# Plain fp32 units for the own-token projections, nine weight slots, a later LayerNorm and an earlier load of two vectors

**Profiler page.** The page is one execution under the profiler, slowest core; times in us unless marked ns, Lnnn a source line. Parts: engine busy times, 40 slices in busy tenths (PEclk is TensorE's granted clock), DMA queues, the critical chain, the costliest instruction groups (busy, mean ns, idle before and its releaser), DMA issues.

```text
span 1011.8 us, 10256 instructions; the slowest of 8 cores (996.4 to 1011.8 us)
## 1 busy us (share of the span) xinstructions
PE 815.0 (81%) x3927; PEld 633.3 (63%) x3927; DVE 739.4 (73%) x546; ACT 615.5 (61%) x478; POOL 152.7 (15%) x132
## 2 busy tenths in 40 slices
PE   4679998999990999999877777977767767768875
PEld 4577676797890879878655665655545545546653
DVE  3476699968760576677778988877777777777777
ACT  5256566655540574666756777666666666666666
POOL 0000001999999000000000000000000000000000
PEclk9989999999995899999999789999999999998898
DMA  9868689988771477989999999999999999999992
GB/s 286 266 202 266 250 295 333 307 282 312 265 281 67 162 268 265 314 307 300 320 318 337 344 339 337 348 339 343 340 336 344 339 345 332 345 341 336 341 359 93
DMA packets 47309, 301.04 MB, mean 298 GB/s; under 512 B 7743, under 2 KB 10175, under 8 KB 11485
## 3 DMA queue, kind: packets, MB, share of 16 engines
q1 hardware_dynamic: 46109, 299.66, 87.6%
q10 hardware_dynamic: 1152, 0.73, 0.3%
HBM read 298.66 MB, written 1.71 MB: 297 GB/s over the span
## 4 chain that ended last, share of the span: by engine, by line
PE 35%; DMA 30%; POOL 15%; DVE 8%; ACT 6%; issue 5%; ACTq 0%; POOLq 0%; SPq 0%; DVEq 0%
DMA w_raw<-in_w_up 10%; POOL tap L501 8%; POOL acc L510 7%; PE M L627 6%; DMA w_raw<-in_w_gate 6%; DMA w_raw<-in_w_down 6%; DVE w_lo L975 6%; PE M L628 6%; ACT w_hi L766 4%; DMA idx_b<-in_idx_ln_b 3%; PE M L603 3%; DMA w_raw<-in_w_o 3%; PE M L594 2%; PE M L596 2%; PE M L595 2%
## 5 line engine op out<-in xcount | busy, mean ns | idle before, releaser
L975 DVE TENSOR_TENSOR w_lo<-w_raw,w_hi 128x2048 fp32r<-128x2048 f32 (+1 forms) x277 | 637.8, 2321 | 104.7 <-ACT w_hi L766 104.0
L766 ACT ACTIVATE w_hi<-w_raw 128x2048 fp32r<-128x2048 f32 (+1 forms) x277 | 526.2, 1911 | 216.8 <-PE M L596 46.6
L501 POOL TENSOR_TENSOR tap<-u_all,conv_w_sb 128x256 f32<-128x256 f32 x62 | 80.0, 1292 | 176.6 <-DVE u_all L1122 171.7
L627 PE MATMUL M<-w_hi,h_own 128*128 128x512 f32 x224 | 93.3, 417 | 15.6 <-issue 14.5
L627 PE MATMUL PT<-w_hi,h_own 128*128 128x512 f32 x176 | 73.5, 418 | 36.2 <-DVE w_lo L975 25.4
L627 PE MATMUL S<-w_hi,h_own 128*128 128x512 f32 x176 | 73.7, 419 | 21.0 <-DVE w_lo L975 18.6
L628 PE MATMUL M<-w_lo,h_own 128*128 128x512 f32 x224 | 90.1, 402 | 0.0
L594 PE MATMUL M<-w_hi,h_hi 128*128 128x512 f32 x192 | 78.0, 406 | 4.9 <-DVE w_lo L975 3.0
L596 PE MATMUL M<-w_hi,h_lo 128*128 128x512 f32 x192 | 76.1, 396 | 0.0
L595 PE MATMUL M<-w_lo,h_hi 128*128 128x512 f32 x192 | 76.0, 396 | 0.0
L510 POOL TENSOR_TENSOR acc<-acc,tap 128x256 f32<-128x256 f32 x60 | 72.9, 1215 | 0.3
(11 more groups left out here) (203 smaller groups left out, 1072.2 us busy)
## 6 DMA issues: line engine op xcount, KB each, us to landing
w_raw<-in_w_gate SPq DMA_DIRECT2D x44, 1024.0 KB, 15.1
w_raw<-in_w_up SPq DMA_DIRECT2D x44, 1024.0 KB, 13.1
w_raw<-in_w_down SPq DMA_DIRECT2D x40, 1024.0 KB, 15.1
w_raw<-in_w_k SPq DMA_DIRECT2D x16, 1024.0 KB, 7.8
w_raw<-in_w_q SPq DMA_DIRECT2D x16, 1024.0 KB, 6.7
w_raw<-in_w_v SPq DMA_DIRECT2D x16, 1024.0 KB, 7.7
w_raw<-in_w_ga SPq DMA_DIRECT2D x16, 1024.0 KB, 6.3
w_raw<-in_w_gb SPq DMA_DIRECT2D x16, 1024.0 KB, 6.9
```

The costliest lines, as they stand in the source:

```text
L501: g.tensor_tensor(tap[:, k % 2], window, along(conv_w[:, four, k:k + 1]), ALU.mult)\
L627: mm(out[:], both, hi[:, quarter(kk)], start=start and kk == 0, stop=False)
L766: fn(w_hi[:, n % RING_HI, 0:width(n)], w_raw[:, n % RING_RAW, 0:width(n)], ACT.Copy).then_inc(hi_ready, 1)
L975: v.tensor_tensor(w_lo[:, n % RING_RAW, 0:w], w_raw[:, n % RING_RAW, 0:w], w_hi[:, n % RING_HI, 0:w].bitcast(f32), ALU.subtract).then_inc( ...
```

**Timings so far.**

- time, median of 3 runs: 1019.47 us (1016.06 to 1023.76)
- profiled execution, slowest of 8 cores: 1011.8 us span (cores 996.4 to 1011.8)
- busy: PE 815.0, PEld 633.3, DVE 739.4, ACT 615.5, POOL 152.7 us
- HBM read, mean rate: 298.66 MB, 297 GB/s over the span
- high parts (ACT, L766): 277 of 1911 ns
- low parts (DVE, L975): 277 of 2321 ns
- mean granted TensorE clock: 0.953

**Task.**

```python
h = rms_norm(x); z = h @ w_in                 # a, b, q, k, v, qi, ki, wi, ga, gb
u = a * sigmoid(b)                            # conv branch
c = silu(layer_norm(depthwise_conv(u))) @ w_conv_out
score = sum_h wi * relu(qi . layer_norm(ki))  # indexer, keeps the top keys
o = softmax(q . k over the kept keys) @ v
m = sigmoid(ga) * c + sigmoid(gb) * (o @ w_attn_out)
x1 = x + m @ w_out
h = rms_norm(x1)
y = rms_norm(x1 + (silu(h @ w_gate) * (h @ w_up)) @ w_down)
```

**Change tried.** The 228 own-token units are no longer split. Their activations are kept as plain fp32 with 64 columns (`h_own`, `m_own`, `s_own`, `o_own`, `h2_own`, `act`), the raw weights are the moving operand, and successive matmuls write to the lower and the upper 64 output partitions in turn: for the projections the two halves hold sums over even and odd blocks of the contraction and are added later as before; for w_down they hold alternate quarters of the output, so that the end of the kernel reads each quarter from PSUM directly. The last four w_down units are laid out anew, as two blocks by 1024 columns. The steps that made high and low parts of the activations go away. ScalarE and VectorE convert the 49 remaining units. The ring has nine raw slots instead of seven and three high slots instead of four. The LayerNorm is placed 44 units after the last conv unit instead of 28. The two vectors of the indexer's LayerNorm are loaded right after `vecs`, ahead of the input's statistics, instead of last of the small loads.

```diff
...
-RING_RAW, RING_HI = 7, 4
+RING_RAW, RING_HI = 9, 3
+SPLIT = ("ki", "k", "v", "conv_a", "conv_b")
...
+    split_units = [n for n, x in enumerate(chunk_of) if x[0] in SPLIT]
+    split_no = {n: m for m, n in enumerate(split_units)}
...
-    LN_AT = end["conv_a", 1] + 28
+    LN_AT = end["conv_a", 1] + 44
...
-        h_own = sb("h_own", [P, KD, 2 * T], f32r)
+        h_own = sb("h_own", [P, KD, T])
...
+            halves = (slice(0, T), slice(T, P))
...
-                hi, lo = w_hi[:, n % RING_HI, :], w_lo[:, n % RING_RAW, :]
-                pe.wait_ge(hi_ready, n + 1)
-                pe.wait_ge(lo_ready, n + 1)
+                raw = w_raw[:, n % RING_RAW, :]
+                if name in SPLIT:
+                    hi, lo = w_hi[:, split_no[n] % RING_HI, :], w_lo[:, n % RING_RAW, :]
+                    pe.wait_ge(hi_ready, split_no[n] + 1)
+                    pe.wait_ge(lo_ready, split_no[n] + 1)
+                else:
+                    pe.wait_ge(raw_full[n % RING_RAW], 16 * (n // RING_RAW + 1))
...
-                            mm(M[c][:], ident[0:T, :], x1[:, quarter(c)], start=True, stop=False)
-                start, stop = u == 0 and name != "last", u == cnt - 1 or name == "last"
+                            mm(M[c][halves[c % 2], :], ident[0:T, 0:T], x1[:, quarter(c)], start=True, stop=False)
...
-                        pe.wait_ge(act_lo, i + 1)
-                    for part in (hi, lo):
-                        for c in range(4):
-                            done = mm(M[c][:], act[:, i % 2, u, :], part[:, quarter(c)], start=False, stop=False)
+                        pe.wait_ge(act_ready, i + 1)
+                    for c in range(4):
+                        done = mm(M[c][halves[c % 2], :], act[:, i % 2, u, :], raw[:, quarter(c)], start=False, stop=False)
+                elif name == "last":
+                    pe.wait_ge(act_ready, i + 1)
+                    for kk in range(2):
+                        for c in (u // 2 * 2, u // 2 * 2 + 1):
+                            done = mm(M[c][halves[c % 2], :], act[:, i % 2, u % 2 * 2 + kk, :],
+                                      raw[:, quarter(2 * kk + c % 2)], start=False, stop=u % 2 == 1 and kk == 1)
...
                     for kk in range(KU):
-                        both = own[:, u * KU + kk, :]
-                        mm(out[:], both, hi[:, quarter(kk)], start=start and kk == 0, stop=False)
-                        done = mm(out[:], both, lo[:, quarter(kk)], start=False, stop=stop and kk == KU - 1)
+                        done = mm(out[halves[kk % 2], :], own[:, u * KU + kk, :], raw[:, quarter(kk)],
+                                  start=start and kk < 2, stop=stop and kk >= 2)
                 done.then_inc(units_used, 1)
...
             def high(n):
-                if n >= N:
+                if n not in split_no:
                     return
+                m = split_no[n]
                 sc.wait_ge(raw_full[n % RING_RAW], 16 * (n // RING_RAW + 1))
-                if n >= RING_HI:
-                    sc.wait_ge(units_used, n - RING_HI + 1)
-                fn(w_hi[:, n % RING_HI, 0:width(n)], w_raw[:, n % RING_RAW, 0:width(n)], ACT.Copy).then_inc(hi_ready, 1)
+                if m >= RING_HI:
+                    sc.wait_ge(units_used, split_units[m - RING_HI] + 1)
+                fn(w_hi[:, m % RING_HI, 0:width(n)], w_raw[:, n % RING_RAW, 0:width(n)], ACT.Copy).then_inc(hi_ready, 1)
...
             sc.dma_start(vecs[:], a["vecs"]).then_inc(vecs_in, 16)
+            sc.dma_start(idx_g[:], a["idx_ln_g"][0].partition_broadcast(P)).then_inc(idx_in, 16)
+            sc.dma_start(idx_b[:], a["idx_ln_b"][0].partition_broadcast(P)).then_inc(idx_in, 16)
...
-            sc.dma_start(idx_g[:], a["idx_ln_g"][0].partition_broadcast(P)).then_inc(idx_in, 16)
-            sc.dma_start(idx_b[:], a["idx_ln_b"][0].partition_broadcast(P)).then_inc(idx_in, 16)
...
+                fn(o_own[:, 2 * p:2 * p + 2, :], X[:, 0:2 * T].rearrange("p (h t) -> p h t", t=T), ACT.Copy)\
+                    .then_inc(o_ready, 1)
...
-                sc.wait_ge(units_used, N - 3 + c)
-                if c >= 2:
-                    sc.wait_ge(y_sum, c - 1)
-                fn(lo_half[:, c % 2, :], M[c][T:P, :], ACT.Copy).then_inc(y_lo, 1)
-                for d in [c - 1] * (c > 0) + [c] * (c == 3):
-                    sc.wait_ge(y_sum, d + 1)
-                    if d:
-                        sc.wait_ge(y_squared, d)
-                    fn(junk2[:], x1[:, quarter(d)], ACT.Square, accum_out=ssq[0:T, d:d + 1]).then_inc(y_squared, 1)
+                sc.wait_ge(units_used, N - (0 if c >= 2 else 2))
+                half = slice(c % 2 * T, c % 2 * T + T)
+                if c:
+                    sc.wait_ge(y_squared, c)
+                fn(junk2[:], M[c][half, :], ACT.Square, accum_out=ssq[0:T, c:c + 1]).then_inc(y_squared, 1)
...
             def low(n):
-                if n >= N:
+                if n not in split_no:
                     return
-                dve.wait_ge(hi_ready, n + 1)
+                dve.wait_ge(hi_ready, split_no[n] + 1)
                 w = width(n)
                 v.tensor_tensor(w_lo[:, n % RING_RAW, 0:w], w_raw[:, n % RING_RAW, 0:w],
-                                w_hi[:, n % RING_HI, 0:w].bitcast(f32), ALU.subtract).then_inc(lo_ready, 1)
+                                w_hi[:, split_no[n] % RING_HI, 0:w].bitcast(f32), ALU.subtract).then_inc(lo_ready, 1)
...
-            v.tensor_copy(h_own[:, :, 0:T], h_hi[:, :, KEYS - T:KEYS].bitcast(f32)).then_inc(h_own_ready, 1)
-            v.tensor_copy(h_own[:, :, T:2 * T], h_lo[:, :, KEYS - T:KEYS].bitcast(f32)).then_inc(h_own_ready, 1)
+            v.tensor_tensor(h_own[:], h_hi[:, :, KEYS - T:KEYS].bitcast(f32), h_lo[:, :, KEYS - T:KEYS].bitcast(f32), ALU.add)\
+                .then_inc(h_own_ready, 1)
...
+                    v.tensor_tensor(m_own[:, four, :], m_t[:], mc[:, four, :], ALU.add).then_inc(m_ready, 1)
...
-    shared["w_down_last"] = columns(w_down[-KU * P:], KU, NU)
+    shared["w_down_last"] = columns(w_down[-KU * P:], 2, 2 * NU)
...
```

More of the change, by code:

```diff
@@ L280, in in_h @@
             place_h[0] += n
-            assert place_h[0] <= at_h + 8 * KD * KEYS + 8 * KD * T
+            assert place_h[0] <= at_h + 8 * KD * KEYS + 4 * KD * T
             return t
-        m_own = in_h("m_own", [P, KD, 2 * T], f32r)
+        m_own = in_h("m_own", [P, KD, T])
         mc = in_h("mc", [P, KD, T])
@@ L296, in build @@
         tap = sb("tap", [P, 2, KC // 2, T])
-        s_own = sb("s_own", [P, KC, 2 * T], f32r)
+        s_own = sb("s_own", [P, KC, T])
         at_att = place[0]
@@ L304, in build @@
         end_x = place[0]
-        o_own = sb("o_own", [P, HEADS, 2 * T], f32r)
+        o_own = sb("o_own", [P, HEADS, T])
         at_scr = place[0]
@@ L325, in build @@
         assert place[0] <= nc.sbuf_usable_end, (place[0], nc.sbuf_usable_end)
[L327 to L330, removed]
+        h2_own = sb("h2_own", [P, KD, T], offset=at_att)
+        g_final = sb("g_final_sb", [T, D], offset=at_att + 4 * KD * T)
+        act = sb("act", [P, 2, KU, T], offset=at_att + 4 * KD * T + 4 * D)
+        assert at_att + 4 * KD * T + 4 * D + 8 * KU * T <= end_x
         lo_half = sb("lo_half", [T, 2, NU], offset=at_scr)
         silu_t = sb("silu_t", [P, KU, T], offset=at_scr + 8 * NU)
-        act_f = sb("act_f", [P, KU, T], offset=at_scr + 8 * NU + 4 * KU * T)
         junk2 = sb("junk2", [T, NU], offset=at_scr + 8 * NU + 8 * KU * T)
@@ L369, in build @@
             sem(n) for n in ("sig_ready", "u_ready", "u_T_done", "u_evac", "hist_joined", "conv_done"))
-        mean_done, mean_ready, centred, c_squared, var_done, ln_std, var_read, s_scaled, s_f, s_hi, s_ready = (
+        mean_done, mean_ready, centred, c_squared, var_done, ln_std, var_read, s_scaled, s_ready = (
             sem(n) for n in ("mean_done", "mean_ready", "centred", "c_squared", "var_done", "ln_std", "var_read",
-                             "s_scaled", "s_f", "s_hi", "s_ready"))
+                             "s_scaled", "s_ready"))
         k_copied, v_copied = sem("k_copied"), sem("v_copied")
@@ L375, in build @@
         cv_full, v_stored, small_out = sem("cv_full"), sem("v_stored"), sem("small_out")
-        scores_done, scored, max_ready, exp_done, p_ready, probs_done, pT_ready, pv_done, o_hi, o_ready = (
+        scores_done, scored, max_ready, exp_done, p_ready, probs_done, pT_ready, pv_done, o_ready = (
             sem(n) for n in ("scores_done", "scored", "max_ready", "exp_done", "p_ready", "probs_done", "pT_ready",
-                             "pv_done", "o_hi", "o_ready"))
-        gates_ready, m_sum, m_hi, m_ready = sem("gates_ready"), sem("m_sum"), sem("m_hi"), sem("m_ready")
-        lo_copied, x1_half, x1_ready, x1_squared, ffn_std, h2_tok, h2_T_done, h2_hi, h2_ready = (
+                             "pv_done", "o_ready"))
+        gates_ready, m_ready = sem("gates_ready"), sem("m_ready")
```

(75 more changed lines are left out.)

**After the run.** The edit saved 4.8% of the run time.

The changed kernel took 973.83 us, the median of four runs (968.34 to 982.9), against 1017.76 us before. In some runs the cores of one die show a lower granted clock and take longer; ratios here leave such runs out. The ratio is 0.952, 95% interval 0.944 to 0.960, that is 49 us. The profiled execution spans 966.5 us on its slowest core, core 0, which was also the slowest before (1011.8 us).

What follows compares the result with a forecast made beforehand. TensorE was taken to set the pace until about 500 us, the weight transfers from 560 us on. The terms 26.7 + 14.3 + 6 + 5 + 6 + 5 = 63 us led from 1019.5 to about 957 us, range 938 to 977.

Steps and rivals of the forecast that it cites:

- The wait: Before 500 us: TensorE's 26.7 us for GpSimd's convolution goes, since 16 more units, over 40 us of work, stand before it.
- TensorE's load: Own-token units: four plain fp32 matmuls take at most 2.15 us a unit, nearer 1.8 pipelined, so TensorE's work hardly changes.
- The way to a slower kernel: Accumulating chains: halves don't overlap, a unit takes 3.5 us, kernel ends near 1170 us; slower by over 1% given 0.03.
- The start: Before 500 us: the 14.3 us wait for the indexer vectors goes.
- Small waits on conversions: On the path before 500 us: some 6 us of these go.
- Clock and shorter units: Before 500 us: some 5 us go, from the reduced clock (0.66) around the long wait and from shorter units.
- The two slots: When transfers become the limit: two more megabytes are already in place, worth 6 us.
- The end: Last unit of the kernel: needs no conversion and no second half copied, about 5 us.

**Why the prediction was right, and which of its steps were not.**

The forecast was 957 us with a range of 938 to 977, against 973.83 us measured. The main cause of the gain is a wait of TensorE for GpSimd's convolution, 26.7 us near 304 to 330 us of the old kernel, that is gone. On the slowest core of the profiled execution the column block finished just before the wait was 8.7 us ahead of the old kernel, and the next one 41.2 us. Two parts of the change each remove this wait by themselves. The forecast credited one of them, the later LayerNorm, and gave the other, the plain fp32 units, no share of it; in the changed kernel the units already do it.

**The wait: right size, one of two sufficient parts.** The forecast gave the 26.7 us to the LayerNorm's place 16 units later. Moved alone in the old kernel, the LayerNorm brought 26 us (ratio 0.974). But the changed kernel with the LayerNorm at its old place ran at 0.951, like the changed kernel (0.952): the plain fp32 units, which the forecast valued at no more than shorter small waits, had removed the wait already. With the units alone changed, the kernel had a ratio of 0.964. That the sum held this term is luck as far as the units go: by the same steps a forecast for the units alone would have left it out. The way goes over two engines. VectorE no longer makes the low parts of 228 units, and GpSimd's convolution took 117 us from first to last instruction instead of 157. The sum closes: in the old kernel TensorE stood before the LayerNorm's first matmuls 26.6 us before the convolution was done, on every core, and in the changed kernel with the LayerNorm at its old place it came there 13.3 us after, on every core. Together that is 40 us, the 157 less the 117. These are VectorE and GpSimd of the kernel before in order of time (start us, duration us), first with both busy, then alone in the long wait:

```profile
202.38 2.71 DVE L975 TENSOR_TENSOR w_lo<-w_raw,w_hi 128x2048 fp32r<-128x2048 f32 x1
202.90 2.77 POOL L510 TENSOR_TENSOR acc<-acc,tap 128x256 f32<-128x256 f32 x1
205.75 0.62 POOL L501 TENSOR_TENSOR tap<-u_all,conv_w_sb 128x256 f32<-128x256 f32 x1
206.33 0.74 POOL L510 TENSOR_TENSOR acc<-acc,tap 128x256 f32<-128x256 f32 x1
...
317.75 0.72 POOL L510 TENSOR_TENSOR acc<-acc,tap 128x256 f32<-128x256 f32 x1
318.55 0.62 POOL L501 TENSOR_TENSOR tap<-u_all,conv_w_sb 128x256 f32<-128x256 f32 x1
```

An addition of GpSimd takes 0.72 us by itself and 2.77 us when VectorE's subtraction of two SBUF tiles is under way: it was started 0.5 us after the subtraction and ended 0.6 us after it. In the changed kernel the means fell from 1.29 to 0.98 us (products) and from 1.22 to 0.87 us (additions):

```profile
L503 POOL TENSOR_TENSOR tap<-u_all,conv_w_sb 128x256 f32<-128x256 f32 x62 | 60.5, 976 | 164.8 <-DVE u_all L1108 159.9 <-POOL acc L512 0.3
L512 POOL TENSOR_TENSOR acc<-acc,tap 128x256 f32<-128x256 f32 x60 | 52.2, 870 | 0.3
```

That VectorE is the cause is shown by the kernel in which VectorE subtracted a spare tile for each own-token unit and nothing used the result, with seven slots and the LayerNorm at its old place: the means rose to 1.13 and 1.38 us, TensorE waited 25.6 us again, and about 30 us were lost. The Trainium skill says, in SBUF — State Buffer, section "Who interferes with whom", that a VectorE instruction with two SBUF inputs contends with a GpSimd instruction that reads SBUF; the page's section "Summary: rules for kernel authors" adds that the second one to issue is fully blocked until the first has finished. The traces agree, with 0.72 against 2.77 us.

**TensorE's load: right.** A unit took 1.87 us before and 1.8 to 1.9 us after, so the change of form alone neither halved nor doubled it. The way to a slower kernel, column halves that don't overlap, at 3.5 us a unit, did not occur. The Trainium skill, in TensorEngine Tiling (Array Packing), section "Key Properties", says that different tiles can execute in parallel; four plain fp32 matmuls of 128x64 by 512 in 1.87 us agree.

**The start: 14.3 us forecast, 12.3 us measured on the profiled core.** Over the eight cores this lead was between -1.8 and 16.9 us, 7.0 in the median, since only the profiled core had waited 14.3 us before and the others 0 to 11.8. With the vectors loaded last again in the changed kernel, 13 us were lost (ratio 0.965): there VectorE waits 16.6 to 20.2 us for them on every core, so the early load is worth more in the changed kernel than in the old one. The early load has a price that the forecast left out: on the slowest core the squares of the second half of the input x began at 15.37 us instead of 10.33; over the eight cores the median moved from 11.1 to 13.1 us. A kernel with seven slots and the early load showed the same delay (14.2 us), one with nine slots and the late load did not (12.0 us), so it comes with the order of the loads.

**Small waits on conversions, 6 us: not there.** TensorE idled 5.6 us of 60 to 200 us before and 5.0 after; from 200 to 440 us, the long wait aside, it idled less than 0.5 us in either kernel. The chain that ended last shows why: between 125 and 170 us its steps are conversions in both kernels, and these belong to conv units, which are still split. Two lines of it, from the kernel after:

```profile
126.97 2.29 DVE w_lo L964
130.69 4.49 DVE w_lo L964 x2
```

**Clock and shorter units, 5 us: 3 to 4.5 us came back, and the profiled core lost 8.** Units got shorter by 0.1 us at most. With the units alone changed and the LayerNorm at its old place, the lead grew by 29.7 to 31.1 us across the place of the old wait, and the wait itself was 26.6 us, so the recovered clock around it was worth 3 to 4.5 us. In the changed kernel this was outweighed: on the slowest core the mean granted clock was 0.94 of full speed from 200 to 300 us and 0.97 from 345 to 440 us, where it had been 1.00 in both stretches, and about 8 us of lead were lost (4.1 us between the second and third column blocks of q, and 4.4 of the 8.3 us between the first block finished after the old wait and the last gate block; the other 3.9 are the LayerNorm's matmuls). Core 7, on the other die, kept 1.00 and lost 2 us; that die's median span was 956.8 us against 963.6. With the LayerNorm at its old place the clock was 0.99 to 1.00 on all cores and the time the same, so what lowered it on one die stays open.

**The two slots, 6 us: right.** With seven slots the changed kernel had 0.958 instead of 0.952, and its median core was 8 us later. The transfers set the pace from the last split unit on (the DMA engines' busy share was 1.00 from 440 to 560 us), and two units of 3.1 us are then already in place. This needs the early load of the vectors: without it the nine-slot kernel ran at 0.965, where seven slots, also without it, gave 0.964.

**The end, 5 us: a little more.** These are the end of the chain after (start us, us), and ScalarE's high parts from 984 us on before (ns least, median and most, first and last start):

```profile
932.65 22.78 DMA w_raw<-in_w_down_last
955.43 0.04 issue
955.48 1.96 PE M L614 x8
```

```profile
L766 ACT ACTIVATE w_hi<-w_raw x5: 1897/1899/1917, 983.8 to 993.9; 128x2048 fp32r<-128x2048 f32 x5
```

After, the last unit landed at 955.4 us, 11.1 us ahead of the end at 966.5, and TensorE started at once. Before, its high part was begun at 993.9 us, so it had landed by then, at least 17.9 us ahead of the end at 1011.8. That is 6.8 us or more.

On the profiled core the terms were then 28.6 (the wait with the clock around it: 41.2 less 8.7, less the 3.9 us of LayerNorm matmuls, which now come later), 12.3 (the start), 0 (small waits), minus 8 (clock), 6 (slots) and 6.8 us (the end): 45.7, where the forecast had 26.7 + 14.3 + 6 + 5 + 6 + 5 = 63. The difference of the two spans is 45.3 us; the 6 us of the slots come from another run and the end is a lower bound, so the agreement is closer than the terms are known. The forecast was 17 us too low, and its largest misses are the clock (13 us) and the conversions (6 us). The measured time lies 3 us inside the upper end of the range.

**What to carry to other kernels.**

Before crediting the end of a wait to a new place in the schedule, ask whether the rest of the change moves what is waited for: an engine off the critical path (VectorE here) can set the speed of the one that is on it (GpSimd). A form that leaves TensorE's time per unit at about 1.87 us was still worth 37 us, through the engines it relieved. And when part of a transfer-bound kernel is made faster, its gain ends where the transfers take over; there only earlier starts, deeper buffers and the tail count.

**What the runs showed of the hardware.**

- Four plain fp32 matmuls of 128x64 by 512, written in turn to the two halves of the output partitions, take 1.8 to 1.9 us; eight fp32r matmuls of 128x128 by 512 take 1.87 us. With 64 stationary columns the work of splitting the operands on two other engines bought TensorE nothing.
- GpSimd's 128x256 addition took 0.72 us alone and up to 2.77 us beside a VectorE subtraction with two SBUF inputs; the convolution's 122 products and additions took 153 us in sum beside the old kernel's VectorE and 113 us in the changed one.
- A small load issued behind weight transfers lands late: 16.2 us to 49.8 us for one vector spread over 128 partitions in the old kernel, with two megabytes of x and seven units of weights issued ahead of it. Issued at 1.7 us, together with the first unit of weights, it was there before anybody waited for it, but x was used 2 us later in the median of the cores, 5 us on one.
